# Hybrid attention trunk: one PSUM piece per unit for the turned probabilities of the last stage

## Chip, cores, metric

One NeuronCore of a Trainium2 chip runs the whole program. The metric is device time in microseconds, the median of several executions. A profile is of one execution.

## The reference

One decoder layer over 1024 positions with width 1024, in float32: RMSNorm, one input projection, three attention mixers side by side, gates, output projection, residual, final RMSNorm. The stage at hand is part of the third mixer, a sparse attention with 8 heads of 64 in 2 groups. Two of its branches are computed here, for each head:

```python
# window branch: dist < 512;  selected branch: 8 chosen blocks of 64 keys, causal
sc = q @ k.T * d ** -0.5 - slope[h] * dist
p = softmax(where(valid, sc, -1e30))
o = p @ v
# out = gate0 * o_cmp + gate1 * o_slc + gate2 * o_win
```

## The kernel before

The program runs phases one after another; the last but one, `nsa_phase` (L1656), holds both branches. Its work is cut into units: one unit is one head, one branch and one tile of 128 queries. `UN` is 128: 8 heads, each with 8 window units and then 8 units of the selected branch. Within a branch the query tiles go in the order `QT_ORDER` = 7, 3, 6, 2, 5, 1, 4, 0. A window unit reads the last 5 key tiles at most, a selected unit reads all key tiles up to its own (blocks not chosen are masked by the bias). So the units of a head have 5, 4, 5, 3, 5, 2, 5, 1 key tiles of 128 in the window half and 8, 4, 7, 3, 6, 2, 5, 1 in the full half: 66 tiles. Units with even numbers are wide (5 to 8 tiles), odd ones narrow (1 to 4).

A unit passes through these steps, each on one engine, in strict order on each engine:

- PE `scores(n)` (L1955): products of queries and keys, high and low part, into `n_scores`, two buffers (two banks for even units, one for odd).
- DVE `add_bias(n)` (L1807): adds the bias, scales, keeps the row's extreme, writes `n_probs` (4 buffers).
- ACT `exponentials(n)` (L1753), in place, with the row sums.
- PE `turn(n)` (L1972): one transpose per key tile into PSUM, `n_turned`.
- ACT `high_part(n)` (L1760): copies to float16, `n_probsT_high`.
- DVE `low_part(n)` (L1824): the rest, scaled value less high part, float16, `n_probsT_low`.
- PE `values(n)` (L1980): three small matmuls per tile into `n_outp`.

In each turn of its loop PE does `scores(n + 2)`, `turn(n)`, `values(n - 2)`; ACT does `exponentials(n + 1)`, `high_part(n)`; DVE does `add_bias(n + 2)`, `low_part(n)`. Once per 8 units ACT also brings an output block out of PSUM (L1777), DVE inverts sums (L1836), and GpSimd weighs and adds blocks. GpSimd and the DMA queue also prepare the output projection's weights meanwhile.

The turned probabilities go through PSUM in runs of at most four tiles (one bank). `softmax_chunks` makes the runs and counts them: 192 for 128 units, two for each wide unit and one for each narrow. Three banks `n_turned0` to `n_turned2` and six SBUF buffers each of high and low parts rotate by run number `g`. PE waits before a run until the low part of run `g - 3` is done (L1977).

PSUM is full: scores 3 banks, turned 3, outputs 2.

Of the kernel before, what the change touches and what calls it, by code (L numbers as in the profile page):

```python
# [830 lines left out]
def softmax_chunks(tiles_of_unit):  # L831
    runs = [chunks_of(t) for t in tiles_of_unit]
    before = [0]
    for r in runs:
        before.append(before[-1] + len(r))
    return runs, before
# [819 lines left out]
def nsa_phase(nc, feat_dram, gate_dram, stacks, vbs, vw, ya, yr, ident, vscale, glog, unsel, keys_high, keys_low, raw, wl, gates,  # L1656
# [4 lines left out]
    for n in range(UN):  # L1661
        qt = QT_ORDER[n % NT]
        tiles.append(list(range(max(qt - 4, 0), qt + 1)) if n % HU < NT else list(range(qt + 1)))
    runs, before = softmax_chunks(tiles)
    AHEAD = 2
    PS, TS, GS = 4, 3, 6
    GU = RC * HU
    SLABS = 3
    MASKED = [qt for qt in QT_ORDER if qt >= SEL_T]
# [8 lines left out]
    with ExitStack() as ctx:  # L1678
# [10 lines left out]
        guess = sb("n_a_rsqrt", [P, 2, NT * A_H], F32)  # L1689
        small = sb("n_a_small", [P, 4], F32)  # L1690
        mb = sb("n_bias_chosen", [P, MASK_COLS[-1][1]], F32)
        pth = sb("n_probsT_high", [P, GS, 4, P], F16)
        red = sb("n_out", [P, 2, NT, HD], F32)
        squares = sb("n_a_squares", [P, S], F32)
        pr = sb("n_probs", [P, PS, S], F32)
        ptl = sb("n_probsT_low", [P, GS, 4, P], F16)
        nmax = sb("n_negated_max", [P, 4, NT], F32)
        sums = sb("n_sums", [P, 4, NT], F32)
        sc = [ctx.enter_context(nc.psum_tensor(f"n_scores{i}", [P, (2 - i) * 512], F32)) for i in range(2)]
        tp = [ctx.enter_context(nc.psum_tensor(f"n_turned{i}", [P, 4, P], F32)) for i in range(TS)]  # L1700
        ov = [ctx.enter_context(nc.psum_tensor(f"n_outp{i}", [P, 512], F32)) for i in range(2)]

        raw_in = [sem(f"n_raw_in{i}") for i in range(2)]
# [47 lines left out]
        @block.scalar  # L1751
        def _(act):
            def exponentials(n):  # L1753
                w = len(tiles[n]) * P
                hb, qt = n // NT, QT_ORDER[n % NT]
                act.wait_ge(biased, n + 1)
                nc.scalar.activation(pr[:, n % PS, 0:w], pr[:, n % PS, 0:w], ACT.Exp, scale=-1.0,  # L1757
                                     bias=nmax[:, hb % 4, qt:qt + 1], accum_out=sums[:, hb % 4, qt:qt + 1]).then_inc(exped, 1)

            def high_part(n):  # L1760
                for i, run in enumerate(runs[n]):
                    g = before[n] + i
                    act.wait_ge(turned, g + 1)
                    if g >= GS:
                        act.wait_ge(valued, g + 1 - GS)
                    k = len(run)
                    nc.scalar.activation(pth[:, g % GS, 0:k, :], tp[g % TS][:, 0:k, :], ACT.Copy,  # L1767
                                         scale=PSCALE).then_inc(t_high, 1)

            def bring_out(hb):  # L1770
                act.wait_ge(valued, before[NT * (hb + 1)])
                if hb == 0:
                    for i in range(2):
                        act.wait_ge(sig.stored[i], STORED)
                if hb >= 2:
                    act.wait_ge(added, hb - 1)
                nc.scalar.copy(red[:, hb % 2, :, :], ov[hb % 2][:, :].rearrange("p (q d) -> p q d", q=NT)).then_inc(headed, 1)  # L1777

            exponentials(0)
            for n in range(UN):  # L1780
                if n + 1 < UN:
                    exponentials(n + 1)
                high_part(n)
                if n % NT == 2 and n > NT:
                    bring_out(n // NT - 1)

        @block.vector
        def _(dve):
# [18 lines left out]
            def add_bias(n):  # L1807
                w = len(tiles[n]) * P
                at = score_layout(len(tiles[n]))[0]
                h, br, qt = place(n)  # L1810
                if n == 0:
                    dve.wait_ge(win_in, 16)
                if n >= PS:
                    dve.wait_ge(turned, before[n + 1 - PS])
                dve.wait_ge(scored, n + 1)
                b = bw[:, CW - w:CW] if br == 0 else bf[:, S - w:S]
                if br == 1 and qt >= SEL_T:
                    dve.wait_ge(masked, SEL_T * (h // RC) + MASKED.index(qt) + 1)
                    b = mb[:, MASK_COLS[qt - SEL_T][0]:MASK_COLS[qt - SEL_T][1]]
                nc.vector.tensor_tensor_reduce(out=pr[:, n % PS, 0:w], in0=sc[n % 2][:, at:at + w], in1=b,  # L1820
                                               scale=-slope8(h), scalar=BIG, op0=ALU.add, op1=ALU.min,
                                               accum_out=nmax[:, n // NT % 4, qt:qt + 1]).then_inc(biased, 1)

            def low_part(n):  # L1824
                for i, run in enumerate(runs[n]):
                    g = before[n] + i
                    dve.wait_ge(t_high, g + 1)
                    k = len(run)
                    nc.vector.scalar_tensor_tensor(out=ptl[:, g % GS, 0:k, :], in0=tp[g % TS][:, 0:k, :], scalar=PSCALE,  # L1829
                                                   in1=pth[:, g % GS, 0:k, :], op0=ALU.mult,  # L1830
                                                   op1=ALU.subtract).then_inc(t_low, 1)

            def invert_sums(hb):
                s = sums[:, hb % 4, :]
# [3 lines left out]
            def write_last():  # L1838
                h, br = LAST // 2, LAST % 2
                s, last, out = sums[:, LAST % 4, :], red[:, LAST % 2, :, :], y_of(h)  # L1840
                dve.wait_ge(inverted, LAST + 1)
                ch.link(nc.vector.tensor_tensor(s.unsqueeze(2), s.unsqueeze(2), gate_of(h, 2 - br), ALU.mult))
                dve.wait_ge(added, LAST)
                dve.wait_ge(valued, before[NT * (LAST + 1)])
                ch.link(nc.vector.tensor_tensor(last, ov[LAST % 2][:, :].rearrange("p (q d) -> p q d", q=NT), over_blocks(s),
                                                ALU.mult))
                nc.vector.tensor_tensor(out, out, last, ALU.add).then_inc(headed, 1)
# [105 lines left out]
        @block.tensor  # L1953
        def _(pe):
            def scores(n):  # L1955
                h, br, qt = place(n)
                c = h // RC
                if n % GU in (0, NT):
                    if (c, br) != (0, 0):
                        pe.wait_ge(k_ready, 2 * c + br)  # L1960
                if n >= 2:
                    pe.wait_ge(biased, n - 1)
                q = qs[:, h, qt * P:(qt + 1) * P]
                first = tiles[n][0]
                parts = [(sc[n % 2][:, at:at + w], slice(first * P + key, first * P + key + w))
                         for at, key, w in score_layout(max(len(tiles[n]), 2))[1]]
                for out, keys in parts:
                    nc.tensor.matmul(out, q, kh[br][:, keys], start=True, stop=False)  # L1968
                    mm = nc.tensor.matmul(out, q, kl[br][:, keys], start=False, stop=True)  # L1969
                mm.then_inc(scored, 1)  # L1970

            def turn(n):  # L1972
                pe.wait_ge(exped, n + 1)
                for i, run in enumerate(runs[n]):
                    g = before[n] + i
                    if g >= TS:
                        pe.wait_ge(t_low, g + 1 - TS)  # L1977
                    transpose_run(pe, nc, tp[g % TS], pr[:, n % PS, :], run, tiles[n][0], ident).then_inc(turned, 1)

            def values(n):  # L1980
                h, br, qt = place(n)
                hb = n // NT
                g_of = h // RC
                if n % NT == 0 and hb >= 2:
                    pe.wait_ge(headed, hb - 1)
                for i, run in enumerate(runs[n]):
                    g = before[n] + i
                    pe.wait_ge(t_low, g + 1)
                    values_run(nc, ov[hb % 2][:, HD * qt:HD * (qt + 1)], pth[:, g % GS], ptl[:, g % GS], run,
                               lambda kt: vbs[:, kt, KV + g_of, :, :] if br == 1 else vw[:, kt, g_of, :, :],  # L1990
                               i == 0, i == len(runs[n]) - 1).then_inc(valued, 1)

            pe.wait_ge(seam.s_q_ready, C_H + 1)
            scores(0)
            scores(1)
            pe.wait_ge(seam.s_summed, C_H)
            pe.wait_ge(sig.copied, sig.halves)
            for n in range(UN):
                if n + AHEAD < UN:
                    scores(n + AHEAD)  # L2000
                turn(n)
                if n >= 2:
                    values(n - 2)
            values(UN - 2)
            values(UN - 1)


# [345 lines left out]
```

## Time and profile before

| | us |
|---|---|
| median of 3 runs | 787.72 |
| lowest, highest | 787.69, 789.58 |
| profiled execution | 786.02 |
| its span | 784.0 |
| PE, DVE, ACT, GpSimd busy | 728.5, 545.8, 420.3, 185.9 |
| mean granted TensorE clock | 0.983 |

Busy is time in which an engine has at least one instruction open; successive instructions overlap by about a tenth of a microsecond, so busy time is less than the sum of durations, and an engine shown as busy may still have room. The stage's first turn is at 491.9 us of the span, its last high part at 680.1.

### The profile page before, as it was taken

Reading aid. Unit: us, or ns where it says so; the run is one execution under the profiler, and the core shown is the slowest. Engines: PE = TensorE matmul, PEld = TensorE weight load, DVE = VectorE, ACT = ScalarE, POOL = GpSimd, SP = SyncE. Lnnn points to the kernel's source line nnn. Section 1 sums busy time; section 2 is a strip of 40 time slices with the busy share of each in tenths; the row PEclk is TensorE's granted clock in tenths of the full one; section 3 lists DMA queues with packets and bytes.
Section 4 is the critical chain, followed back from the end, with each engine's and each line's share of the span. In section 5 each row is a group of like instructions: output and inputs, shape, how many; then the busy total and the mean of one; then the engine's idle time right before and its main releaser. Section 6 shows DMA issues by size and latency. Waiting matters only on the chain.

```text
span 784.0 us, 15595 instructions
## 1 busy us (share of the span) xinstructions
PE 728.5 (93%) x5980; PEld 627.9 (80%) x5980; DVE 545.8 (70%) x1259; ACT 420.3 (54%) x981; POOL 185.9 (24%) x118
## 2 busy tenths in 40 slices
PE   4699999899999999878999998998999999899996
PEld 4699887577777777657888887888989999788885
DVE  5876322044789898957788987999999999943232
ACT  6755221112566566647743331988999999822121
POOL 2662100000000000001143331526167443121220
PEclk9899999999999999999999998999999999999999
DMA  8610546355125651116243321400002111053431
GB/s 329 215 61 1 179 147 171 124 138 172 55 58 137 179 132 54 55 55 163 68 113 107 111 80 63 116 2 3 2 3 82 36 49 56 32 171 119 138 107 54
DMA packets 34090, 77.13 MB, mean 98 GB/s; under 512 B 5472, under 2 KB 14048, under 8 KB 33376
## 3 DMA queue, kind: packets, MB, share of 16 engines
q1 hardware_dynamic: 34016, 76.13, 31.8%
q8 instruction: 48, 0.79, 0.4%
q14 instruction: 26, 0.21, 0.1%
HBM read 57.77 MB, written 18.35 MB: 97 GB/s over the span
## 4 chain that ended last, share of the span: by engine, by line
PE 61%; DVE 15%; ACT 12%; issue 8%; DMA 2%; SPq 1%; POOL 0%; ACTq 0%; DVEq 0%; POOLq 0%
ACT n_probs L1757 5%; DVE n_probs L1820 4%; ACT n_probsT_high L1767 4%; PE o_acc L2198 3%; PE o_acc L2197 3%; PE o_acc L2196 3%; PE features L788 3%; PE a_projected L199 3%; PE features L790 3%; PE features L789 3%; PE a_projected L201 3%; PE a_projected L200 3%; PE nat L802 3%; PE nat L769 2%; PE s_projected L199 2%
## 5 line engine op out<-in xcount | busy, mean ns | idle before, releaser
L1757 ACT ACTIVATE n_probs<-n_probs,n_negated_max 128x640 f32<-128x640 f32 (+7 forms) x128 | 94.9, 741 | 20.6 <-DVE n_negated_max L1820 19.7
L1829 DVE SCALAR_TENSOR_TENSOR n_probsT_low<-n_turned,n_probsT_high 128x512 f16<-128x512 f32 (+3 forms) x192 | 94.3, 519 | 14.0 <-ACT n_probsT_high L1767 11.7
L183 POOL TENSOR_TENSOR w_and_keys_low<-w_raw,w_and_keys_high 128x1024 fp32r<-128x1024 f32 x6 | 15.0, 2500 | 296.2 <-ACT w_and_keys_high L168 296.0
L842 PE MATMUL n_turned<-identity,n_probs 128*128 128x128 f32 x528 | 80.2, 276 | 4.2 <-ACT n_probs L1757 3.4
L1767 ACT ACTIVATE n_probsT_high<-n_turned 128x512 f16<-128x512 f32 (+3 forms) x192 | 81.1, 458 | 2.4 <-PE n_turned L842 1.8
L1968 PE MATMUL n_scores<-w_and_keys_high,stacks 128*128 128x256 f32 (+2 forms) x192 | 74.6, 388 | 2.0 <-DVE n_negated_max L1820 1.9
L842 PEld LDWEIGHTS n_turned<-identity,n_probs 128*128 128x128 f32 x528 | 60.2, 140 | 13.1 <-ACT n_probs L1757 10.0
L199 PE MATMUL a_projected<-xT_high,w_and_keys_high 128*128 128x512 f32 x144 | 57.9, 402 | 4.4 <-DVE staged L221 3.8
L1969 PE MATMUL n_scores<-w_and_keys_low,stacks 128*128 128x256 f32 (+2 forms) x192 | 61.6, 332 | 0.0
L201 PE MATMUL a_projected<-xT_high,w_and_keys_low 128*128 128x512 f32 x144 | 56.8, 395 | 0.0
L200 PE MATMUL a_projected<-xT_low,w_and_keys_high 128*128 128x512 f32 x144 | 56.8, 395 | 0.0
L1017 ACT ACTIVATE a_probsT_high<-a_turned 128x512 f16<-128x512 f32 (+3 forms) x48 | 21.8, 489 | 62.5 <-PE a_turned L842 62.3
L1007 ACT ACTIVATE branches_b_c<-branches_b_c,a_negated_max 128x1024 f32<-128x1024 f32 (+7 forms) x64 | 49.4, 776 | 1.1 <-DVE a_negated_max L1066 1.1
L1066 DVE CUSTOM_DVE_ANT_0 branches_b_c<-a_scores,bias_full 128x1024 f32<-128x1024 f32 (+7 forms) x64 | 46.5, 751 | 1.6 <-PE a_scores L1124 1.5
L2196 PE MATMUL o_acc<-stacks,o_yT_high 128*128 128x512 f32 x116 | 45.6, 393 | 0.0
L2198 PE MATMUL o_acc<-stacks,o_yT_low 128*128 128x512 f32 x116 | 45.2, 390 | 0.0
L2197 PE MATMUL o_acc<-w_out_low,o_yT_high 128*128 128x512 f32 x116 | 45.2, 389 | 0.0
L788 PE MATMUL features<-xT_high,w_and_keys_high 128*128 128x512 f32 x112 | 44.0, 393 | 0.0
L789 PE MATMUL features<-xT_low,w_and_keys_high 128*128 128x512 f32 x112 | 43.6, 389 | 0.0
L790 PE MATMUL features<-xT_high,w_and_keys_low 128*128 128x512 f32 x112 | 43.6, 389 | 0.0
L2124 DVE TENSOR_TENSOR o_residual<-o_acc,o_residual 128x512 f32<-128x512 f32 x16 | 11.1, 692 | 46.0 <-PE o_acc L2198 46.0
L1820 DVE CUSTOM_DVE_ANT_0 n_probs<-n_scores,bias_window 128x640 f32<-128x640 f32 x64 | 41.1, 643 | 1.0 <-PE n_scores L1969 1.0
(287 smaller groups left out, 2141.3 us busy)
## 6 DMA issues: line engine op xcount, KB each, us to landing
w_raw<-in_w_feat SPq DMA_DIRECT2D x23, 512.0 KB, 4.0
weights_then_b_and_s_raw<-features SPq DMA_DIRECT2D x30, 256.0 KB, 4.8
stacks<-a_parts SPq DMA_DIRECT2D x48, 128.0 KB, 4.0
features<-staged SPq DMA_DIRECT2D x22, 256.0 KB, 4.3
branches_b_c<-in_x SPq DMA_DIRECT2D x8, 512.0 KB, 3.9
silu_gates<-staged SPq DMA_DIRECT2D x16, 256.0 KB, 2.0
gatesT<-silu_gates SPq DMA_DIRECT2D x8, 512.0 KB, 5.3
keys_and_w_out_raw<-in_w_out SPq DMA_DIRECT2D x4, 1024.0 KB, 5.0
```

The source lines that it names most:

```text
L199: self.nc.tensor.matmul(bank[:, :], a, self.xh[:, k, cols], start=(k == 0), stop=False)
L200: self.nc.tensor.matmul(bank[:, :], a, self.xl[:, k, cols], start=False, stop=False)
L201: mm = self.nc.tensor.matmul(bank[:, :], b, self.xh[:, k, cols], start=False, stop=(k == KT - 1))
L842: mm = nc.tensor.transpose(dst[:, j, :], src[:, c:c + P], ident[:, :])
L1757: nc.scalar.activation(pr[:, n % PS, 0:w], pr[:, n % PS, 0:w], ACT.Exp, scale=-1.0, bias=nmax[:, hb % 4, qt:qt + 1], accum_out=sums[:, hb ...
L1767: nc.scalar.activation(pth[:, g % GS, 0:k, :], tp[g % TS][:, 0:k, :], ACT.Copy, scale=PSCALE).then_inc(t_high, 1)
L1820: nc.vector.tensor_tensor_reduce(out=pr[:, n % PS, 0:w], in0=sc[n % 2][:, at:at + w], in1=b, scale=-slope8(h), scalar=BIG, op0=ALU.add, op ...
L1829: nc.vector.scalar_tensor_tensor(out=ptl[:, g % GS, 0:k, :], in0=tp[g % TS][:, 0:k, :], scalar=PSCALE, in1=pth[:, g % GS, 0:k, :], op0=ALU ...
L1968: nc.tensor.matmul(out, q, kh[br][:, keys], start=True, stop=False)
L2196: nc.tensor.matmul(acc[n % 4][:, :], yh[:, i % 2, k, :], wh[:, k, cols], start=(k == 0), stop=False)
L2197: nc.tensor.matmul(acc[n % 4][:, :], yh[:, i % 2, k, :], wl[:, k, cols], start=False, stop=False)
L2198: mm = nc.tensor.matmul(acc[n % 4][:, :], yl[:, i % 2, k, :], wh[:, k, cols], start=False, stop=(k == KT - 1))
```

## The change

Each unit's turned probabilities are one piece, whatever its width. `n_turned0` becomes a tensor of two banks (8 tiles) for the even, wide units, `n_turned1` has one bank (4 tiles) for the odd, narrow ones: three banks as before, but two buffers that rotate by unit number. The SBUF buffers of high and low parts are 3 of up to 8 tiles in place of 6 of 4, the same space. All counts of the semaphores `turned`, `t_high`, `t_low` and `valued` go by unit. The transposes and matmuls are the same ones.

```diff
-    runs, before = softmax_chunks(tiles)
-    PS, TS, GS = 4, 3, 6
+    PS, TS, GS = 4, 2, 3
-        pth = sb("n_probsT_high", [P, GS, 4, P], F16)
+        pth = sb("n_probsT_high", [P, GS, NT, P], F16)
-        ptl = sb("n_probsT_low", [P, GS, 4, P], F16)
+        ptl = sb("n_probsT_low", [P, GS, NT, P], F16)
-        tp = [... psum_tensor(f"n_turned{i}", [P, 4, P], F32)) for i in range(TS)]
+        tp = [... psum_tensor(f"n_turned{i}", [P, (2 - i) * 4, P], F32)) for i in range(TS)]
...
             def high_part(n):
-                for i, run in enumerate(runs[n]):
-                    g = before[n] + i
-                    act.wait_ge(turned, g + 1)
-                    if g >= GS:
-                        act.wait_ge(valued, g + 1 - GS)
-                    k = len(run)
-                    nc.scalar.activation(pth[:, g % GS, 0:k, :], tp[g % TS][:, 0:k, :], ACT.Copy,
-                                         scale=PSCALE).then_inc(t_high, 1)
+                act.wait_ge(turned, n + 1)
+                if n >= GS:
+                    act.wait_ge(valued, n + 1 - GS)
+                k = len(tiles[n])
+                nc.scalar.activation(pth[:, n % GS, 0:k, :], tp[n % TS][:, 0:k, :], ACT.Copy,
+                                     scale=PSCALE).then_inc(t_high, 1)
...
             def low_part(n):
-                for i, run in enumerate(runs[n]):
-                    g = before[n] + i
-                    dve.wait_ge(t_high, g + 1)
-                    k = len(run)
-                    nc.vector.scalar_tensor_tensor(... g % GS ..., tp[g % TS] ...).then_inc(t_low, 1)
+                dve.wait_ge(t_high, n + 1)
+                k = len(tiles[n])
+                nc.vector.scalar_tensor_tensor(... n % GS ..., tp[n % TS] ...).then_inc(t_low, 1)
...
             def turn(n):
                 pe.wait_ge(exped, n + 1)
-                for i, run in enumerate(runs[n]):
-                    g = before[n] + i
-                    if g >= TS:
-                        pe.wait_ge(t_low, g + 1 - TS)
-                    transpose_run(pe, nc, tp[g % TS], pr[:, n % PS, :], run, tiles[n][0], ident).then_inc(turned, 1)
+                if n >= TS:
+                    pe.wait_ge(t_low, n + 1 - TS)
+                transpose_run(pe, nc, tp[n % TS], pr[:, n % PS, :], tiles[n], tiles[n][0], ident).then_inc(turned, 1)
```

`values(n)` likewise waits once for `t_low` at `n + 1` and runs over all its tiles; the bias step's wait is for `turned` at `n + 1 - PS`, the copy of an output block's for `valued` at the unit count.

## Rows read from the trace of the kernel before

**Rows 1.** The page: busy time, share of the span and instructions by engine.
```profile
PE 728.5 (93%) x5980; PEld 627.9 (80%) x5980; DVE 545.8 (70%) x1259; ACT 420.3 (54%) x981; POOL 185.9 (24%) x118
```

**Rows 2.** Busy time by stretch: the stage, then one head of it.
```profile
491.00:681.00 190.00, 183.69 (x2483) 169.44 (x2484) 175.07 (x480) 175.03 (x464) 89.86 (x68) 1.00 0.12 35
620.75:643.91 23.16, 22.82 (x314) 21.25 (x313) 21.39 (x60) 21.87 (x59) 11.52 (x9) 1.00 0.14 47
```

**Rows 3.** Who waited for whom in the stage: us in total, times, longest.
```profile
ACT n_probs L1757 <- DVE n_negated_max L1820: 19.7, 28, 8.1
DVE n_probsT_low L1829 <- ACT n_probsT_high L1767: 11.7, 38, 0.7
...
PE n_turned L842 <- ACT n_probs L1757: 3.4, 13, 0.6
...
ACT n_probsT_high L1767 <- PE n_turned L842: 1.8, 8, 0.2
```

**Rows 4.** ACT's high parts by form: count, busy us, mean ns, idle before.
```profile
L1767 ACT ACTIVATE n_probsT_high<-n_turned 128x512 f16<-128x512 f32 x88 | 51.2, 590 | 2.4 <-PE n_turned L842 1.8
...
L1767 ACT ACTIVATE n_probsT_high<-n_turned 128x128 f16<-128x128 f32 x56 | 15.0, 268 | 0.0
```

**Rows 5.** DVE's low parts by form.
```profile
L1829 DVE SCALAR_TENSOR_TENSOR n_probsT_low<-n_turned,n_probsT_high 128x512 f16<-128x512 f32 x88 | 59.8, 688 | 6.2 <-ACT n_probsT_high L1767 5.2
...
L1829 DVE SCALAR_TENSOR_TENSOR n_probsT_low<-n_turned,n_probsT_high 128x128 f16<-128x128 f32 x56 | 15.7, 282 | 0.5
L1829 DVE SCALAR_TENSOR_TENSOR n_probsT_low<-n_turned,n_probsT_high 128x384 f16<-128x384 f32 x24 | 13.3, 554 | 4.7 <-ACT n_probsT_high L1767 4.7
```

**Rows 6.** ACT in order of time: start us, us, instruction, count.
```profile
618.19 0.77 ACT L1767 ACTIVATE n_probsT_high<-n_turned 128x512 f16<-128x512 f32 x2
...
622.01 1.16 ACT L1757 ACTIVATE n_probs<-n_probs,n_negated_max 128x1024 f32<-128x1024 f32 x1 [0.27 <-DVE n_negated_max L1820]
...
623.42 0.72 ACT L1757 ACTIVATE n_probs<-n_probs,n_negated_max 128x512 f32<-128x512 f32 x1
...
624.14 1.06 ACT L1767 ACTIVATE n_probsT_high<-n_turned 128x512 f16<-128x512 f32 x2
625.10 1.04 ACT L1757 ACTIVATE n_probs<-n_probs,n_negated_max 128x896 f32<-128x896 f32 x1
...
626.60 0.62 ACT L1757 ACTIVATE n_probs<-n_probs,n_negated_max 128x384 f32<-128x384 f32 x1
...
627.20 0.98 ACT L1767 ACTIVATE n_probsT_high<-n_turned 128x512 f16<-128x512 f32 x2
```

**Rows 7.** DVE in order of time.
```profile
597.59 1.21 DVE L1820 CUSTOM_DVE_ANT_0 n_probs<-n_scores,n_bias_chosen 128x1024 f32<-128x1024 f32 x1
...
620.75 1.22 DVE L1820 CUSTOM_DVE_ANT_0 n_probs<-n_scores,n_bias_chosen 128x1024 f32<-128x1024 f32 x1
...
622.69 0.68 DVE L1820 CUSTOM_DVE_ANT_0 n_probs<-n_scores,bias_full 128x512 f32<-128x512 f32 x1
...
624.75 1.29 DVE L1829 SCALAR_TENSOR_TENSOR n_probsT_low<-n_turned,n_probsT_high 128x512 f16<-128x512 f32 x2
625.95 0.55 DVE L1820 CUSTOM_DVE_ANT_0 n_probs<-n_scores,bias_full 128x384 f32<-128x384 f32 x1
...
627.46 0.90 DVE L1820 CUSTOM_DVE_ANT_0 n_probs<-n_scores,n_bias_chosen 128x768 f32<-128x768 f32 x1
...
632.89 0.81 DVE L1820 CUSTOM_DVE_ANT_0 n_probs<-n_scores,bias_window 128x640 f32<-128x640 f32 x1
```

**Rows 8.** PE's turns in order of time.
```profile
620.34 0.71 PE L842 MATMUL n_turned<-identity,n_probs 128*128 128x128 f32 x5
...
623.30 1.09 PE L842 MATMUL n_turned<-identity,n_probs 128*128 128x128 f32 x8
...
625.10 0.60 PE L842 MATMUL n_turned<-identity,n_probs 128*128 128x128 f32 x4
...
626.41 0.93 PE L842 MATMUL n_turned<-identity,n_probs 128*128 128x128 f32 x7
```

More of the change, by code:

```diff
@@ L1699, in nsa_phase @@
         sc = [ctx.enter_context(nc.psum_tensor(f"n_scores{i}", [P, (2 - i) * 512], F32)) for i in range(2)]
-        tp = [ctx.enter_context(nc.psum_tensor(f"n_turned{i}", [P, 4, P], F32)) for i in range(TS)]
+        tp = [ctx.enter_context(nc.psum_tensor(f"n_turned{i}", [P, (2 - i) * 4, P], F32)) for i in range(TS)]
         ov = [ctx.enter_context(nc.psum_tensor(f"n_outp{i}", [P, 512], F32)) for i in range(2)]
@@ L1760, in high_part @@
             def high_part(n):
-                for i, run in enumerate(runs[n]):
-                    g = before[n] + i
-                    act.wait_ge(turned, g + 1)
-                    if g >= GS:
-                        act.wait_ge(valued, g + 1 - GS)
-                    k = len(run)
-                    nc.scalar.activation(pth[:, g % GS, 0:k, :], tp[g % TS][:, 0:k, :], ACT.Copy,
-                                         scale=PSCALE).then_inc(t_high, 1)
+                act.wait_ge(turned, n + 1)
[4 more added lines that the diff above has]
+                                     scale=PSCALE).then_inc(t_high, 1)
             def bring_out(hb):
-                act.wait_ge(valued, before[NT * (hb + 1)])
+                act.wait_ge(valued, NT * (hb + 1))
                 if hb == 0:
@@ L1813, in add_bias @@
                 if n >= PS:
-                    dve.wait_ge(turned, before[n + 1 - PS])
+                    dve.wait_ge(turned, n + 1 - PS)
                 dve.wait_ge(scored, n + 1)
@@ L1824, in low_part @@
             def low_part(n):
-                for i, run in enumerate(runs[n]):
-                    g = before[n] + i
-                    dve.wait_ge(t_high, g + 1)
-                    k = len(run)
-                    nc.vector.scalar_tensor_tensor(out=ptl[:, g % GS, 0:k, :], in0=tp[g % TS][:, 0:k, :], scalar=PSCALE,
-                                                   in1=pth[:, g % GS, 0:k, :], op0=ALU.mult,
-                                                   op1=ALU.subtract).then_inc(t_low, 1)
+                dve.wait_ge(t_high, n + 1)
+                k = len(tiles[n])
+                nc.vector.scalar_tensor_tensor(out=ptl[:, n % GS, 0:k, :], in0=tp[n % TS][:, 0:k, :], scalar=PSCALE,
+                                               in1=pth[:, n % GS, 0:k, :], op0=ALU.mult, op1=ALU.subtract).then_inc(t_low, 1)
             def invert_sums(hb):
@@ L1843, in write_last @@
                 dve.wait_ge(added, LAST)
-                dve.wait_ge(valued, before[NT * (LAST + 1)])
+                dve.wait_ge(valued, UN)
                 ch.link(nc.vector.tensor_tensor(last, ov[LAST % 2][:, :].rearrange("p (q d) -> p q d", q=NT), over_blocks(s),
@@ L1985, in values @@
                     pe.wait_ge(headed, hb - 1)
[L1986 to L1991, printed above, removed]
+                pe.wait_ge(t_low, n + 1)
+                values_run(nc, ov[hb % 2][:, HD * qt:HD * (qt + 1)], pth[:, n % GS], ptl[:, n % GS], tiles[n],
+                           lambda kt: vbs[:, kt, KV + g_of, :, :] if br == 1 else vw[:, kt, g_of, :, :],
+                           True, True).then_inc(valued, 1)
             pe.wait_ge(seam.s_q_ready, C_H + 1)
```

## The prediction, made before the changed kernel ran

> **What bounds the kernel now.** I read the page first: over the whole span PE is busy 93%, DVE 70%, ACT 54% [rows 1]. That is an average over stages and says nothing about this one, so I next cut out the last attention stage, 491 to 681 us. There PE is busy 183.7 of 190 us, DVE 175.1 and ACT 175.0 [rows 2]. No engine is alone at the limit; three run almost full, each handing to the next. PE's figure overstates its load, because the modelled end of a matmul lies some 0.16 us behind the start of the next; in the second row of the group it reads 22.8 of one head's 23.16 us.
>
> The waits of the stage say who sets the pace [rows 3]. DVE's low part waits 11.7 us for ACT's high part, ACT's exponentials wait 19.7 us for DVE's bias step (8.1 of them once, at the start), PE's turns wait 3.4 us for the exponentials. ACT and DVE hold each other, and PE's turn is in between. So the quantity to follow is not busy time but the loop: exponentials of unit n (ACT), turn n (PE), high part n (ACT), low part n (DVE), the bias step queued behind it, the exponentials that need that bias.
>
> Then the durations by form. ACT's high part takes 0.268 and 0.590 us for 1 and 4 tiles [rows 4]; DVE's low part 0.282, 0.554, 0.688 [rows 5]. Straight lines through the ends: high 0.160 + 0.107 per tile, low 0.147 + 0.135 per tile. Last, the order in time of one full-attention half on ACT, DVE and PE [rows 6, 7, 8], which gives the distances between hand-overs. The bias step of the 8-tile unit starts at 597.59 and at 620.75 [rows 7], so one head (16 units) lasts 23.16 us; there are 8 heads.
>
> **What the change removes.** A wide unit (5 to 8 tiles, 8 of 16 per head) has one high and one low instruction where it had two: 64 fewer on ACT and 64 fewer on DVE. The work per tile stays. What one saves is less than the fixed term: two back-to-back pieces of 4 overlap. On DVE the pair takes 1.29 us [rows 7] against 2 x 0.688, on ACT 1.06 [rows 6] against 2 x 0.590. So one 8-tile low part at 0.147 + 8 x 0.135 = 1.23 us saves 0.06, one 8-tile high part at 0.160 + 8 x 0.107 = 1.02 saves 0.04. Over the stage: DVE 64 x 0.06 = 3.8 us, ACT 64 x 0.04 = 2.6 us of engine time, if it counts at all. No row shows ACT or this DVE operation reading across two banks; the bounds I use for the 8-tile form are 1.02 (the line) and 1.06 (the pair) on ACT, 1.23 and 1.29 on DVE. I take the line, as DVE's bias step over 1024 columns (1.22 us, also two banks) lies where its own 0.68 for 512 columns, less a fixed term like the 0.147, would put it [rows 7].
>
> The Trainium skill, page "VectorE: DVE Perf Modes", section "The TRN2 errata — SBUF-src ops pay a fixed extra latency per instruction", says that one large tile pays the fixed cost once and many small ones each time, and lists 172 ACT and 120 DVE cycles for PSUM to SBUF; by that 64 x 0.143 = 9.2 us of ACT and 64 x 0.125 = 8.0 us of DVE would go. The fixed terms in rows 4 and 5 agree with it (0.160, 0.147), but the pairs in rows 6 and 7 show most of each hidden behind the piece before, so I do not use it for the sum.
>
> **What the change adds.** Three hand-overs become coarser. (a) ACT's high part now waits for all tiles of the turn, not four: a turn of 4 tiles takes 0.60 us, of 5 0.71, of 7 0.93, of 8 1.09 [rows 8], of 6 between, 0.82. The first piece is ready at 0.60 and the whole at the end: up to 0.49 us later for 8 tiles, 0.33 for 7, 0.22 for 6, 0.11 for 5. (b) DVE's low part waits for the whole high part. From the start of high to the end of low is now 0.59 + 0.04 + 1.29 = 1.92 us with 8 tiles (624.14 to 626.04 in rows 6, 7 is 1.90); then 1.02 + 0.04 + 1.23 = 2.29: 0.39 later. For 7 it is 0.27, for 6 0.16, for 5 0.06. (c) PE's turn of wide unit n+2 waits for the whole low part of unit n (two buffers, not three pieces in rotation). The other waits are loose: the high part's wait for the values of unit n-3 is met, as PE issued them before turn n; the bias step's wait for the turn of n-4 likewise; GpSimd's and SP's queues are not touched; scores, turns and values on PE keep their count and order.
>
> **The walk.** I follow one head with distances read off the rows: exponentials start 0.04 after their bias ends; a turn starts 0.15 after its exponentials (accumulator read included) or when PE is free; high starts at the end of the next unit's exponentials or 0.03 after the turn; low 0.04 after high; the next instruction on ACT starts 0.10 before the end of a high part, on DVE 0.08 before the end of a low part. Applied to today's order these rules give today's starts to 0.03 us.
>
> Window half (units of 5, 4, 5, 3, 5, 2, 5, 1 tiles). Where a 5-tile high part waits for its turn, as at 618.19 [rows 6], it starts up to 0.11 later or, behind the exponentials, as late as those are; the low part ends 0.06 more behind it, but DVE has some waiting there to give. In order: the low part of the first 5-tile unit ends 0.15 late (0.10 from the turn, 0.05 from the forms); behind it the 4-tile bias and its exponentials, 0.14; the next high part behind those, and its low, 0.21 at its end; the 3-tile bias and exponentials, 0.21; the third 5-tile high 0.22, but its low waits for a bias step anyway and ends 0.08 late; the 2-tile exponentials, held by ACT, 0.27; the fourth low ends 0.19 late, its exponentials 0.25. The bias steps of the wide units come out 0, 0.13, 0.14, 0.26 and, that of the 8-tile unit, 0.28 us late.
>
> Full half, now with the 0.28 in it (today's time in brackets, [rows 6 to 8]). 8-tile exponentials 622.29 (622.01) to 623.44; turn 623.59 to 624.68; 4-tile exponentials end 624.35 (624.14). High waits for the turn: 624.71 (624.14) to 625.73, so ACT stands 0.36 us. Low waits for all of it: 625.77 (624.75) to 627.00 (626.04), and DVE, free since 625.02, stands 0.75. Behind that low is queued the 3-tile bias, 626.92 (625.95), and it is what its exponentials need: 627.51 (626.60). ACT meanwhile: 7-tile exponentials 625.63 (625.10) to 626.68, 4-tile high 626.68 to 627.27. The 7-tile turn would start at 626.83 but needs the 8-tile low to be out: 627.03 (626.41) to 627.96. Its high starts behind the 3-tile exponentials at 628.13 (627.20), which hide the turn again; its low 629.08 to 630.17. In the remaining units (6 and 5 tiles) the lateness stays: 6-tile bias 628.12 (627.46), next window half's first bias 633.86 (632.89). So a head gains 0.97 us: 0.28 in the window half, 0.69 in the full half, nearly all of it at the 8-tile unit, where the exponentials of a 4-tile unit and a 1-tile high part (0.72 + 0.26) no longer cover a turn of 1.09.
>
> Sum: 8 x 0.97 = 7.8 us, savings already inside it. Nothing outside the stage changes. The profiled execution took 786.02 us with a span of 784.0; 2 us lie around the span, and it stands 1.7 below the median of the runs, 787.72. So span 791.8, profiled 793.8, median 795.5 us (+1.0%).
>
> Bounds of the walk: if the 8-tile forms cost their upper ends, 0.1 more per full-half unit of 7 or 8 tiles, up to 0.2 per head: 797. If only ACT's stand before the 8-tile high part is lost, 0.36 a head, it is 8 x 0.36 = 2.9: 790.6.
>
> **Rivals.** *Engine time counts, faster.* If ACT and DVE were the limit as 175 of 190 us suggests, the removed fixed terms would shorten the stage: 3.8 us by the pairs, 783.9 us; with the whole fixed term of DVE, 64 x 0.147 = 9.4 us, 778.3. It decides if the high part of a wide unit never waits for its turn and the low part already waits for the last piece. For it: the low part waits only 38 times in 192. Against it: those waits, and 8-tile units whose low part begins at 624.75, 0.03 after the first piece of high and well before the second ends. The Trainium skill's page "VectorE: DVE Perf Modes", in the section named above, speaks for this rival; by its 8.0 us of DVE it would be 779.7. No row decides yet what a piece across two banks costs.
>
> *Absorbed, no change.* The lateness of the full half is caught up by the narrow units' slack, and only the window's 0.28 x 8 = 2.2 us stays: 789.9; with the savings against it about 788. For it: idle time of ACT and DVE of some 15 us. Against: that idle time is itself waiting in the same loop.
>
> *Full latency, much slower.* Each wide unit pays (a) and (b) in full: 0.88 + 0.60 + 0.38 + 5 x 0.17 = 2.7 us per head, 21.7 us, 809 us. It decides if the turn of each wide unit is on the loop, i.e. if narrow exponentials never cover it. Against: in the 5-tile units they cover all but 0.1.
>
> **Chances.** Forecast as walked (792 to 799) 0.72, full latency or near it 0.07, absorbed 0.12 (a third of it still above the bound of slower), faster 0.09. A difference under 0.3% (2.4 us) can't be told from none. So faster 0.09, same 0.08, slower 0.83. Range 788.5 to 800: below it lie the faster cases and a little, above it the full latency.
>
> **What would show it.** Stage from first to last bias step 7 to 8 us longer, all else equal. Bias to bias of the 8-tile units 24.1 us in place of 23.16. 128 high and 128 low parts, the 8-tile ones at about 1.02 and 1.23 us. DVE's wait for the high part far above 11.7 us; ACT's wait for the turn above 1.8; in each full half a stand of DVE of about 0.75 us before the 8-tile low part. I am wrong if the 8-tile forms depart from the lines, if the low part's wait stays near 12 us, or if the head keeps 23.2 us because PE sets the pace.

## The result: slower by about 1%, and where in the profile after it lies

The changed kernel took 795.28 us (median of 4; 794.51 to 796.73), the kernel before 787.71 us in the same comparison. The ratio is 1.0095, with an interval of 1.0072 to 1.0117. The forecast was 795.5.

The page after, busy time by engine, answers to [rows 1]:

```profile
span 793.5 us, 15406 instructions
...
PE 734.2 (93%) x5980; PEld 629.4 (79%) x5980; DVE 542.7 (68%) x1195; ACT 419.9 (53%) x917; POOL 188.1 (24%) x118
```

DVE and ACT issue 64 instructions less each and are busy 3.1 and 0.4 us less; PE issues the same 5980, though its busy time reads 5.7 us more, 2.9 of it in the stage; why is not shown. One steady head, answering to [rows 2], shows the same:

```profile
627.29:651.27 23.98, 23.33 (x314) 21.27 (x313) 20.97 (x51) 21.79 (x51) 11.50 (x9) 1.00 0.15 46
```

PE has its 314 matmuls at a granted clock of 1.00, as before, and DVE and ACT are busy 0.42 and 0.08 us less in a head that is longer. No engine is given more work, and the program is slower: the answer is in the waits.

To measure the stage alone I take it from the start of DVE's first bias step to the end of its last low part. Before, these lie at 489.89 and 681.01 us, after, at 492.82 and 690.12:

```profile
492.82 0.82 DVE L1817 CUSTOM_DVE_ANT_0 n_probs<-n_scores,bias_window 128x640 f32<-128x640 f32 x1 [0.72 <-PE n_scores L1963]
...
689.10 1.02 DVE L1824 SCALAR_TENSOR_TENSOR n_probsT_low<-n_turned,n_probsT_high 128x640 f16<-128x640 f32 x2 [1.03 <-ACT n_probsT_high L1764]
```

That is 191.1 us before and 197.3 after, 6.2 more. The other 2.9 us by which the profiled execution starts its stage later come from phases that neither kernel changes; over all the runs of this study that start lies anywhere between 489.6 and 494.2 us. So single times of the program scatter by a few us. The stage scatters by up to 1 us, because its first window half, ahead of the first 8-tile bias step, lasted anything from 10.3 to 11.4 us. What repeats closely is the rest of it, which grew from 180.6 to 186.9 us, and one steady head, by which I judge each run: the distance between the bias steps of two 8-tile units, 23.16 us before [rows 7]. After, on DVE:

```profile
627.29 1.22 DVE L1817 CUSTOM_DVE_ANT_0 n_probs<-n_scores,n_bias_chosen 128x1024 f32<-128x1024 f32 x1
...
630.19 1.08 DVE L1817 CUSTOM_DVE_ANT_0 n_probs<-n_scores,n_bias_chosen 128x896 f32<-128x896 f32 x1
...
632.02 1.23 DVE L1824 SCALAR_TENSOR_TENSOR n_probsT_low<-n_turned,n_probsT_high 128x1024 f16<-128x1024 f32 x1 [0.74 <-ACT n_probsT_high L1764]
633.16 0.55 DVE L1817 CUSTOM_DVE_ANT_0 n_probs<-n_scores,bias_full 128x384 f32<-128x384 f32 x1
...
640.02 0.81 DVE L1817 CUSTOM_DVE_ANT_0 n_probs<-n_scores,bias_window 128x640 f32<-128x640 f32 x1
```

and on ACT, with PE's turn in a fence of its own:

```profile
629.89 0.72 ACT L1756 ACTIVATE n_probs<-n_probs,n_negated_max 128x512 f32<-128x512 f32 x1
...
630.97 1.02 ACT L1764 ACTIVATE n_probsT_high<-n_turned 128x1024 f16<-128x1024 f32 x1 [0.27 <-PE n_turned L842]
631.89 1.03 ACT L1756 ACTIVATE n_probs<-n_probs,n_negated_max 128x896 f32<-128x896 f32 x1
...
633.76 0.61 ACT L1756 ACTIVATE n_probs<-n_probs,n_negated_max 128x384 f32<-128x384 f32 x1 [0.26 <-DVE n_negated_max L1817]
...
634.39 0.92 ACT L1764 ACTIVATE n_probsT_high<-n_turned 128x896 f16<-128x896 f32 x1
```

```profile
629.84 1.09 PE L842 MATMUL n_turned<-identity,n_probs 128*128 128x128 f32 x8
...
633.40 0.95 PE L842 MATMUL n_turned<-identity,n_probs 128*128 128x128 f32 x7 [0.30 <-DVE n_probsT_low L1824]
```

Read against [rows 6 to 8], this is the sequence predicted at the 8-tile unit. The turn ends at 630.93, ACT's 4-tile exponentials at 630.61, where before the high part began at once, and the 8-tile high part starts only at 630.97: 0.36 us late, of which the row counts 0.27 as idle, as the read of the row sums ends at 630.7. DVE, whose last bias step ended at 631.27, waits until 632.02 for it. The 3-tile bias is queued behind the low part and starts 5.87 us after the 8-tile bias, where it took 5.20 in [rows 7]; ACT then idles for that bias. And the 7-tile turn stands 0.30 us until the 8-tile low part has ended; little hangs on that, as its high part starts at 634.39 and the 3-tile exponentials ahead of it end at 634.37. The full half of this head takes 12.73 us (627.29 to 640.02) where it took 12.14 in [rows 7] (620.75 to 632.89).

The waits of the whole stage, answering to [rows 3]:

```profile
ACT n_probs L1756 <- DVE n_negated_max L1817: 21.5, 34, 7.8
DVE n_probsT_low L1824 <- ACT n_probsT_high L1764: 21.4, 46, 1.0
...
ACT n_probsT_high L1764 <- PE n_turned L842: 5.7, 22, 0.3
PE n_turned L842 <- DVE n_probsT_low L1824: 3.3, 10, 0.6
```

DVE's wait for ACT has grown from 11.7 to 21.4 us, ACT's for the turn from 1.8 to 5.7, and the turn's wait for the low part is new. The forms of the whole pieces lie on the lines drawn from one and four tiles [rows 4, 5]:

```profile
L1764 ACT ACTIVATE n_probsT_high<-n_turned 128x1024 f16<-128x1024 f32 x8 | 8.2, 1024 | 2.2 <-PE n_turned L842 2.2
```

```profile
L1824 DVE SCALAR_TENSOR_TENSOR n_probsT_low<-n_turned,n_probsT_high 128x1024 f16<-128x1024 f32 x8 | 9.8, 1225 | 6.0 <-ACT n_probsT_high L1764 6.0
```

1.02 and 1.23 us: reading across two banks costs nothing that shows in these durations.

### The profile page after: what moved, and what is told of

Its sections match the earlier page's. It is cut to its first block, busy times and chain, and to the rows that moved or that the text cites. A ratio compares the mean times of both kernels' runs of the same rounds, so it can differ in the third digit from the quotient of the medians.

```text
span 793.5 us, 15406 instructions
## 1 busy us (share of the span) xinstructions
PE 734.2 (93%) x5980; PEld 629.4 (79%) x5980; DVE 542.7 (68%) x1195; ACT 419.9 (53%) x917; POOL 188.1 (24%) x118
## 4 chain that ended last, share of the span: by engine, by line
PE 57%; DVE 17%; ACT 10%; issue 9%; DMA 5%; SPq 2%; POOL 1%; ACTq 0%; DVEq 0%; POOLq 0%
PE n_turned L842 4%; DVE n_probs L1817 3%; PE o_acc L2188 3%; PE o_acc L2186 3%; PE o_acc L2187 3%; ACT n_probs L1756 3%; PE a_projected L199 3%; PE a_projected L201 3%; PE a_projected L200 3%; PE nat L802 3%; ACT n_probsT_high L1764 3%; PE features L788 2%; PE features L789 2%; PE features L790 2%; PE s_projected L199 2%
## 5 line engine op out<-in xcount | busy, mean ns | idle before, releaser
L1824 DVE SCALAR_TENSOR_TENSOR n_probsT_low<-n_turned,n_probsT_high 128x640 f16<-128x640 f32 (+7 forms) x128 | 90.3, 706 | 23.9 <-ACT n_probsT_high L1764 21.4
L1764 ACT ACTIVATE n_probsT_high<-n_turned 128x640 f16<-128x640 f32 (+7 forms) x128 | 76.9, 601 | 6.6 <-PE n_turned L842 5.7
L2114 DVE TENSOR_TENSOR o_residual<-o_acc,o_residual 128x512 f32<-128x512 f32 x16 | 11.1, 692 | 46.2 <-PE o_acc L2188 46.2
```

Of the source, the lines that this page charges most:

```text
L1764: nc.scalar.activation(pth[:, n % GS, 0:k, :], tp[n % TS][:, 0:k, :], ACT.Copy, scale=PSCALE).then_inc(t_high, 1)
L1824: nc.vector.scalar_tensor_tensor(out=ptl[:, n % GS, 0:k, :], in0=tp[n % TS][:, 0:k, :], scalar=PSCALE, in1=pth[:, n % GS, 0:k, :], op0=ALU ...
```

## The experiments

All runs but those with the balanced cut and the one that cuts narrow units too start from the changed kernel's two buffers. They share one addition: lists of parts per unit, with separate rules for whether a unit's turn, high part and low part are cut at four tiles (at the bank's edge), and semaphore counts to match.

```diff
+    def parts(n, split):
+        k = len(tiles[n])
+        return [(a, min(a + 4, k)) for a in range(0, k, 4)] if split(n) else [(0, k)]
...
+                for a, b in parts(n, HIGH_SPLIT):
+                    act.wait_ge(turned, reached(n, TURN_SPLIT, TC, b))
...
+                for a, b in parts(n, LOW_SPLIT):
+                    dve.wait_ge(t_high, reached(n, HIGH_SPLIT, HC, b))
```

What each run gave, in us. "Head" is the steady head, with its window half (8 units) and full half, all from starts of DVE's bias steps; "rest" is the stage from the first 8-tile bias step on, without the first window half that scatters:

| kernel | head | window | full | stage | rest | ratio to before (interval) |
|---|---|---|---|---|---|---|
| before | 23.16 | 11.02 | 12.13 | 191.1 | 180.6 |  |
| changed | 23.98 | 11.25 | 12.73 | 197.3 | 186.9 | 1.0095 (1.0072 to 1.0117) |
| old grain, new buffers | 23.16 | 11.02 | 12.13 | 191.0 | 180.7 | 1.0008 (0.9988 to 1.0027) |
| high part early | 23.67 | 11.24 | 12.43 | 195.4 | 184.3 | 1.0054 (1.0035 to 1.0074) |
| low part early | 23.69 | 11.13 | 12.55 | 196.0 | 184.7 | 1.007 (1.0051 to 1.0089) |
| low part early, same waits again | 23.69 | 11.14 | 12.55 | 195.2 | 184.7 | one run |
| coarse, old count | 24.61 | 11.65 | 12.96 | 203.4 | 192.1 | one run |
| window half whole | 23.07 | 11.00 | 12.07 | 190.9 | 179.7 | one run |
| 8-tile unit whole | 23.79 | 11.02 | 12.76 | 195.8 | 185.5 | one run |
| all but 8-tile whole | 23.49 | 11.25 | 12.24 | 193.3 | 182.7 | 1.003 (1.001 to 1.0051) |
| balanced cut | 23.01 | 10.88 | 12.13 | 190.5 | 179.3 | 0.9974 (0.9957 to 0.9991) |
| balanced cut, again | 23.00 | 10.87 | 12.12 | 189.5 | 179.2 | 0.9985 (0.9967 to 1.0002) |
| narrow units cut too | 23.60 | 11.26 | 12.34 | 195.8 | 184.4 | 1.0041 (1.0021 to 1.0061) |
| mixed | 22.95 | 10.88 | 12.07 | 189.4 | 178.5 | 0.9985 (0.9966 to 1.0005) |

**Old grain, new buffers.**

```diff
+    TURN_SPLIT, HIGH_SPLIT, LOW_SPLIT = (lambda n: True), (lambda n: True), (lambda n: True)
```

> The changed kernel's two buffers, one of them of two banks, with the old grain of hand-over: turn signalled, high and low parts cut at four tiles; only PE's turn still waits for the whole low part of unit n-2. If the coarse hand-overs on ACT and DVE are what costs (my theory), one head lasts 23.16 to 23.3 us as before and the time is that of the kernel before, within 1 us. If the loss is the rotation (two buffers, the turn's wait), one head stays near 24.0 us and the time near +6 us.

The head is 23.16 us and every half as before. Two buffers by unit, and a turn that waits for the whole low part of unit n-2, cost nothing as long as the pieces are fine. The rival (the rotation alone is the loss) is out, and with it (c) as a cause of its own.

**High part early; low part early.**

```diff
+    TURN_SPLIT, HIGH_SPLIT, LOW_SPLIT = (lambda n: True), (lambda n: True), (lambda n: False)
```

```diff
+    TURN_SPLIT, HIGH_SPLIT, LOW_SPLIT = (lambda n: False), (lambda n: True), (lambda n: True)
```

> Turn signalled and high part cut at four tiles, low part of a unit in one piece. Removes only the high part's wait for the whole turn. My theory: the 8-tile high part starts about 0.3 us earlier than in the changed kernel, one head lasts 23.5 to 23.7 us, the time is +3 to +4.5 us on the kernel before. If the turn's grain is all of the loss, 23.2 us a head and +0; if none of it, 24.0 us and +6.5.

> Turn of a unit signalled once, high and low parts cut at four tiles. Removes only the low part's wait for the whole high part. My theory: high starts as late as in the changed kernel, low 0.4 us earlier behind it; one head 23.4 to 23.6 us, +2 to +3.5 us on the kernel before. With the run in which only the high part is early the two losses should add up to about the 6.5 us of the changed kernel's stage. If the low part's grain is nothing, 24.0 us a head.

Each alone gives back 0.3 of the 0.82 us a head, so (a) and (b) both count. With high early, DVE waits 0.42 us before the 8-tile low part, in place of 0.74; with low early, 0.32. On DVE, the first of these two:

```profile
625.54 1.22 DVE L1833 CUSTOM_DVE_ANT_0 n_probs<-n_scores,n_bias_chosen 128x1024 f32<-128x1024 f32 x1
...
629.96 1.22 DVE L1840 SCALAR_TENSOR_TENSOR n_probsT_low<-n_turned,n_probsT_high 128x1024 f16<-128x1024 f32 x1 [0.42 <-ACT n_probsT_high L1780]
```

The expectation that the two losses add up to the changed kernel's failed. What is left is 0.51 and 0.53, together 1.04, more than 0.82. The next run gives a reason: these two lack some or all of the saved instructions, 64 of the 128 with the high part early and all with the low part early.

**Coarse hand-overs with the old count of instructions.** Turn once a unit, high and low each in two pieces, and the first low piece too waits for the last high piece.

```diff
-                    dve.wait_ge(t_high, reached(n, HIGH_SPLIT, HC, b))
+                    dve.wait_ge(t_high, HC[n + 1])
```

> The changed kernel's hand-overs (high waits for the whole turn, low for the whole high part) with the old count of instructions: high and low parts of wide units in two pieces each. Shows what the 128 saved instructions are worth. If the 0.06 us a low part and 0.04 a high part saved are on the loop: 0.1 to 0.4 us a head over the changed kernel's 23.98, so 24.1 to 24.4. If they lie off it, 23.98.

24.61 us, 0.63 more than the changed kernel, above the range I gave. So the 128 saved instructions are worth 0.63 us a head where the hand-overs are coarse: high and low then stand one behind the other in the loop, and the savings of both count, 8 x (0.06 + 0.04) = 0.8 us at most by the prediction's terms. That both lie on the path is read from the sum; neither engine's share was taken by itself. The change's bookkeeping by head is then: coarser hand-overs +1.45 (23.16 to 24.61), fewer instructions -0.63, sum +0.82.

**The turn by bank.** Meant as low early, but with a bank free when its own low piece is done.

```diff
-                        pe.wait_ge(t_low, LC[n + 1 - TS])
+                        pe.wait_ge(t_low, reached(n - TS, LOW_SPLIT, LC, min(b, len(tiles[n - TS]))))
```

> As the run with early low parts (turn signalled once a unit, high and low in pieces), but PE may write a bank again as soon as the low part has left that bank, not the whole unit. Shows whether the rotation of two buffers costs where the turn is coarse. Theory: the turn there waits for exponentials, not for the low part, so 23.69 us a head as in that run; if the rotation counts, down to 23.4.

The edit changes no wait. The turn is one piece here, so `b` is the whole width of unit n; wide units have at least 5 tiles, and the low piece of unit n-2 that covers 5 tiles is its last. The semaphore value waited for is the old one at every unit. So 23.69 us says nothing of the rotation; the run is the kernel of low early once more, and shows how well things repeat: 23.69 us a head in both, a stage of 196.0 and 195.2, 184.7 without the first window half in both.

What (c) costs beside coarse pieces was therefore not tried. The trace after bounds it for the steady head: the one turn that waits for a low part there is the 7-tile one, 0.30 us, and its high part starts 0.02 us behind the exponentials ahead of it on ACT. What PE does later for that wait holds nobody up either: DVE waits for scores only once in the stage, 0.7 us, at its start.

**Which units.** The changed kernel with pieces again in the full half, so that only the window half is whole; with only the 8-tile unit whole; with all whole but the 8-tile unit. Each line stands for one run, in this order.

```diff
+    TURN_SPLIT, HIGH_SPLIT, LOW_SPLIT = (lambda n: n % HU >= NT), (lambda n: n % HU >= NT), (lambda n: n % HU >= NT)
...
+    TURN_SPLIT, HIGH_SPLIT, LOW_SPLIT = (lambda n: len(tiles[n]) != 8), (lambda n: len(tiles[n]) != 8), (lambda n: len(tiles[n]) != 8)
...
+    TURN_SPLIT, HIGH_SPLIT, LOW_SPLIT = (lambda n: len(tiles[n]) == 8), (lambda n: len(tiles[n]) == 8), (lambda n: len(tiles[n]) == 8)
```

> The changed kernel, but units of the full half turned, copied and subtracted in pieces of four again; only the window half's units (4 and 5 tiles) stay whole. Theory: the two halves' losses are separate; the window half of a later head keeps its 11.25 us, the full half goes back to 12.13, one head 23.38. If the window half is late only because the full half ahead of it was, it too goes back, to 11.02.

> Pieces of four for all units but the 8-tile one, which alone is turned, copied and subtracted whole. My prediction put nearly all of the full half's loss at the 8-tile unit: then the full half takes about 12.7 us as in the changed kernel (12.73). The trace after, where the bias step three units later is 0.68 us late and the next only 0.35, says 12.45 to 12.5, the rest coming from the 7- and 6-tile units; the window half 11.02.

> The changed kernel with one exception: the 8-tile unit, one of 16, is turned, copied and subtracted in two pieces of four. All other units stay whole. The runs with only the 8-tile unit whole and with only the window half whole say that the 8-tile unit carries the whole loss and that the other whole units give a little back: one head 22.9 to 23.1 us against 23.16 before and 23.98 in the changed kernel, 1 to 2 us faster than before. If the 6- and 7-tile units lose too, as my walk had it in part, 23.3 to 23.5.

The first of them, on DVE, one head and its halves:

```profile
622.46 1.21 DVE L1833 CUSTOM_DVE_ANT_0 n_probs<-n_scores,n_bias_chosen 128x1024 f32<-128x1024 f32 x1
...
634.52 0.81 DVE L1833 CUSTOM_DVE_ANT_0 n_probs<-n_scores,bias_window 128x640 f32<-128x640 f32 x1
...
645.53 1.22 DVE L1833 CUSTOM_DVE_ANT_0 n_probs<-n_scores,n_bias_chosen 128x1024 f32<-128x1024 f32 x1
```

634.52 to 645.53 is 11.01: whole units in the window half lose nothing. The head is 23.07, 0.09 less than before. The expectation of 11.25 failed; the other one given there, that the window half is late only because of the full half ahead of it, holds. The 8-tile unit alone:

```profile
600.82 1.22 DVE L1833 CUSTOM_DVE_ANT_0 n_probs<-n_scores,n_bias_chosen 128x1024 f32<-128x1024 f32 x1
...
605.57 1.23 DVE L1840 SCALAR_TENSOR_TENSOR n_probsT_low<-n_turned,n_probsT_high 128x1024 f16<-128x1024 f32 x1 [0.75 <-ACT n_probsT_high L1780]
...
624.61 1.22 DVE L1833 CUSTOM_DVE_ANT_0 n_probs<-n_scores,n_bias_chosen 128x1024 f32<-128x1024 f32 x1
```

The same wait of 0.75 us, a full half of 12.76, a head of 23.79. One unit of 16 carries 0.63 us a head, and by itself the whole loss of the full half. The reading from the trace after, that the later units add to it, was wrong where the 8-tile unit is whole. The third run got 23.49, not the 22.9 to 23.1 that the two runs before suggested, but the 23.3 to 23.5 given for the case that the 7- and 6-tile units lose too:

```profile
621.55 1.21 DVE L1833 CUSTOM_DVE_ANT_0 n_probs<-n_scores,n_bias_chosen 128x1024 f32<-128x1024 f32 x1
...
633.80 0.81 DVE L1833 CUSTOM_DVE_ANT_0 n_probs<-n_scores,bias_window 128x640 f32<-128x640 f32 x1
...
634.91 0.82 DVE L1840 SCALAR_TENSOR_TENSOR n_probsT_low<-n_turned,n_probsT_high 128x640 f16<-128x640 f32 x1 [0.29 <-ACT n_probsT_high L1780]
635.65 0.68 DVE L1833 CUSTOM_DVE_ANT_0 n_probs<-n_scores,bias_window 128x512 f32<-128x512 f32 x1
...
645.04 1.22 DVE L1833 CUSTOM_DVE_ANT_0 n_probs<-n_scores,n_bias_chosen 128x1024 f32<-128x1024 f32 x1
```

Without the 8-tile unit, the whole 7-, 6- and 5-tile units of the full half still cost 23.49 - 23.07 = 0.42 us: 0.17 in their own half and 0.24 in the window half behind them. So the 0.23 us of the window half comes from there. The traces of this run and of the one with the window half whole place it, as distances from an 8-tile bias step. The 7-tile high part, which waits for its whole turn, starts at 6.62 us in place of 6.38, and the bias step of the full half's last 5-tile unit is 0.18 us late. Then that unit's low part, the first shown above, waits 0.29 us, and the 4-tile bias step queued behind it (635.65 above) starts at 14.10 in place of 13.67, 0.43 late. That low part is done between the first two bias steps of the next window half, so its 0.24 is counted there. The 6-tile unit adds nothing that lasts.

The two sources don't add (0.63 + 0.42 - 0.09 = 0.96 against 0.82): lateness from one hides part of the other's. The split of the 0.42 between the 7-tile and the 5-tile unit is read from the trace; no run took them one by one.

**The balanced cut.** From the kernel before, three banks in rotation, cut moved.

```diff
-    runs, before = softmax_chunks(tiles)
+    runs, before = [], [0]
+    for t in tiles:
+        half = len(t) // 2 if len(t) > 4 else 4
+        runs.append([r for r in (t[:half], t[half:]) if r])
+        before.append(before[-1] + len(runs[-1]))
```

> The kernel before with the cut of wide units moved to the middle: 5 tiles as 2 + 3, 6 as 3 + 3, 7 as 3 + 4, 8 as 4 + 4, same count of instructions. If latency of the first piece is what the loop feels, the 5-tile low part starts up to 0.2 us earlier behind its high part and high up to 0.2 us earlier behind the turn: one head 22.7 to 23.0 us, 1.5 to 4 us faster than before. If only the number of instructions and the engines' load count, no change (23.16 us a head).

> The balanced cut again, with the first run's stage 0.6 to 1.2 us shorter than before. The same steady head of 23.01 us, a time 0.1 to 0.3% below the kernel before.

Same count of instructions, and the head falls to 23.0 us, all of it in the window half (11.02 to 10.88), where a 5-tile unit now offers its first piece after two tiles. In the head of [rows 7] the low part of the half's second 5-tile unit waited 0.42 us for the high part and started 1.25 us after the bias step ahead of it; with the balanced cut it starts 0.97 us after, with no wait listed. The mixed run below cuts 6 and 7 tiles at four again and its window half is 10.88 too, so their cut at 3 is worth nothing there. The head gained 0.15 where I expected 0.16 to 0.46. Over the program the two timed comparisons say 0.26% and 0.15% faster; the interval of the second includes no change.

**Narrow units too.** As above with `len(t) > 2` for the condition.

> The kernel before with every unit of more than two tiles cut in the middle, the narrow ones of 3 and 4 tiles too: 32 more pieces on ACT and DVE. If the first piece's latency is what the loop feels everywhere, one head falls below the 23.01 us of the cut of wide units alone, to about 22.9; if the fixed term of the added pieces (0.06 us on DVE, 0.04 on ACT, 4 a head) weighs more, it rises to 23.1 to 23.2. Three banks now rotate over four pieces a pair, so a turn may wait longer.

23.60, above the range given. More grain isn't better here: beyond the engines' added work, four pieces a pair rotate over three banks, and PE, which before waited for low parts hardly at all, waits for them, for its weight loads 11.1 us in the stage:

```profile
PEld n_turned L842 <- DVE n_probsT_low L1833: 11.1, 33, 3.0
```

The longest, 3.0 us, comes once, in the second head. A steady head has four, of about 1.0 us together.

How much of the 0.6 us is rotation and how much is work was not separated.

**Mixed.** New buffers, 5-tile units cut 2 + 3 with the second piece in the second bank, the last wide unit of each window half whole, 6 to 8 tiles cut at four.

```diff
+        c = k // 2 if k == 5 else 4
+        return [(0, min(c, k))] + [(c, k)] * (k > c) if split(n) else [(0, k)]
...
+    TURN_SPLIT = HIGH_SPLIT = LOW_SPLIT = lambda n: n % HU != NT - 2
```

> The best of the earlier runs put together, in the changed kernel's two buffers: 5-tile units cut 2 + 3, except the last wide unit of each window half, which stays whole; 6, 7 and 8 tiles cut at four. The gains were 0.14 us a head in the window half from the balanced cut and 0.07 in the full half from the whole window units, of which only the last stands next to the full half. If that one carries the 0.07, a head takes 22.9 to 23.0 us, 1.5 to 2 us less than before over the stage, the best here; if the two don't add, 23.0 to 23.1.

```profile
622.73 1.21 DVE L1837 CUSTOM_DVE_ANT_0 n_probs<-n_scores,n_bias_chosen 128x1024 f32<-128x1024 f32 x1
...
645.67 1.22 DVE L1837 CUSTOM_DVE_ANT_0 n_probs<-n_scores,n_bias_chosen 128x1024 f32<-128x1024 f32 x1
```

22.95 us: the two gains add, and one whole unit carries the 0.07. From the first 8-tile bias step on, the stage takes 178.5 us against 180.6 before and 179.2 and 179.3 with the balanced cut, the shortest of all. The program took 786.42 us against 788.20 in that comparison. The interval of the ratio, 0.9966 to 1.0005, includes no change, so the gain is shown in the stage and not in the program's time.

## Why the prediction came out, step by step

**The mechanism** was right: the engines save work, the loop over ACT, DVE and PE loses more. The rival of engine time expected a shorter stage; DVE's busy time did fall by 3.1 us over the program, about the 3.8 predicted, ACT's only by 0.4 where 2.6 was predicted, and the stage grew by 6.2. The rival of full latency (2.7 us a head) is out at 0.82, absorption (0.28) likewise.

**Forms across two banks.** Taken from the lines, 1.02 and 1.23; measured 1.024 and 1.225.

**The 8-tile unit.** Predicted: high delayed by its turn by 0.36 us, DVE standing 0.75, the 3-tile bias step 0.69 late beyond the window half's share, the 7-tile turn waiting 0.20 for the low part. Measured: 0.36, 0.74, 0.67 and 0.30. Predicted nearly all of the full half's loss at this unit; the run with it alone whole shows all of it. The full half was predicted 0.69 longer and is 0.60. The prediction says that in the units behind it "the lateness stays", but its own figures fall to 0.38 at the 6-tile bias step and rise again to 0.69 without a working. The traces have this dip: 0.36 at the 6-tile bias step, 0.60 at the last 5-tile one; with only the 8-tile unit whole, 0.36 and 0.63.

**(c), the turn's wait for the whole low part,** stands in the trace after, but fine pieces with that wait lose nothing. Beside coarse pieces no run takes it away; at the 7-tile turn, the only one of a steady head that it holds up, the trace leaves it 0.02 us.

**The window half** is the step that missed. The walk put 0.28 us a head on its own 5-tile units: 0.14 at the 4-tile bias step, growing to 0.28 over the units behind it. Measured against the kernel before, the half grows by 0.23 us. All of it is there at the 4-tile bias step (0.60 late at the half's first bias step, 0.84 at the 4-tile one, 0.83 at the next 8-tile one); the half's own units add nothing, and whole window units alone give 0.09 us a head back. The low part ahead of that 4-tile bias step, with which the walk began as that of "the first 5-tile unit", is the one of the full half's last 5-tile unit. So the walk had one hand-over too small (0.14 for 0.24), gave it to the wrong unit, and had a growth of 0.14 behind it that isn't there. That the two errors nearly cancel, 0.28 against 0.23, is luck.

**The size.** 0.97 us a head was predicted and 0.82 measured, 6.6 us for eight heads and not 7.8. The first three heads differ by 0.69, 0.85 and 0.58 us, and the stage grew by 6.2 us, 6.3 without its first window half. That the median came within 0.3 us of the forecast is partly chance: the timed difference of 7.6 us has an interval of 5.7 to 9.2, and can't tell 6.2 from 7.8. The stage can, as its part behind the first window half repeats to 0.1 us.

**The fixed term.** The prediction quoted the Trainium skill, "VectorE: DVE Perf Modes", "The TRN2 errata — SBUF-src ops pay a fixed extra latency per instruction", for a gain of 8 to 9 us, 1.0 us or more a head, and kept it out of the sum. The fixed terms of single instructions, 0.160 and 0.147 us, lie 0.02 us above that page's 0.143 and 0.125. Of the fixed term, the coarse kernel with the old count shows 0.63 us a head on the path, for 16 instructions (8 on each engine): 0.04 us each, near the overlap-corrected 0.04 and 0.06 and far from 0.16. For 5 tiles the rows have 0.77 us as a pair [rows 6] and 0.70 whole on ACT, 0.88 and 0.82 on DVE, so 0.06 to 0.07 an instruction there. Here rows and page part, because successive pieces overlap.

## What to carry to other kernels

When engines hand tiles to one another in a loop and each is about 92% busy, the size of a piece sets two things: the fixed cost per piece, here 0.04 to 0.07 us where pieces overlap, and the time until the next engine can begin, here 0.3 to 0.5 us for four more tiles. Find the unit for which the work in between no longer covers that second time and walk it through each engine's order; leave that unit in pieces, and merge only where a run shows slack. Time a stage by a period inside it, which here repeats to 0.02 us, where whole runs of the program scatter by several us. And before a run is read as "no effect", compare the values that its waits ask for with the old ones: one of the runs here asked for the same.

## What the runs showed that was not expected

Lateness travels: a unit's coarse hand-over shows up in the half behind it, and the half in which the rows are late is not the half to mend. The losses of two groups of units don't add (0.96 against 0.82). Moving a cut from 4 + 1 to 2 + 3 tiles, at the same number of instructions, was worth 0.15 us a head, more than merging the same units (0.09 with them all whole in the window half).
